# The last third of a kernel's output on GpSimd, beside the first two on VectorE

### What is the reference?

```python
def rms_norm(x, g):
    y = xf * lax.rsqrt(jnp.mean(xf * xf, axis=-1, keepdims=True) + RMS_EPS)
    return y * g

def merge_branches(x, a_core, b_core, c_core, ga, gb, gc, ...):
    ...
    y = jnp.concatenate([a, b, c], axis=-1) @ w_out
    return x + rms_norm(y, ln_post)
```

### What was edited?

The third part is multiplied and added by GpSimd, with the same two operations, after a wait for VectorE's reciprocal (`yrs_done`). VectorE does the first two parts only. The store of the third part waits for GpSimd's semaphore `y_pool` and stays behind the other two in SyncE's order.

```diff
+        yrs_done, y_pool = sem("yrs_done"), sem("y_pool")
...
                 if kind == "yend":
                     for i, part in enumerate(Y_PARTS):
-                        sync.wait_ge(y_done, i + 1)
+                        if i < len(Y_PARTS) - 1:
+                            sync.wait_ge(y_done, i + 1)
+                        else:
+                            sync.wait_ge(y_pool, 1)
                         sync.dma_start(o["y"][:, part, :], yg[:, part, :]).then_inc(y_out, 16)
...
+                if kind == "yend":
+                    part = Y_PARTS[-1]
+                    n = part.stop - part.start
+                    pool.wait_ge(x_own_in, 16)
+                    for i in range(part.start, part.stop):
+                        evacuated(pool, ("y", i))
+                    pool.wait_ge(yrs_done, 1)
+                    link(pool.tensor_tensor(yg[:, part, :], yg[:, part, :], yrs[:].unsqueeze(1).to_broadcast([P, n, OW]), ALU.mult))
+                    pool.tensor_tensor(yg[:, part, :], yg[:, part, :], x_own[:, part, :], ALU.add).then_inc(y_pool, 1)
...
-                    link(dve.reciprocal(yrs[:], yrs[:]))
-                    for part in Y_PARTS:
+                    dve.reciprocal(yrs[:], yrs[:]).then_inc(yrs_done, 1)
+                    dve.wait_ge(yrs_done, 1)
+                    for part in Y_PARTS[:-1]:
                         n = part.stop - part.start
                         link(dve.tensor_tensor(yg[:, part, :], yg[:, part, :], yrs[:].unsqueeze(1).to_broadcast([P, n, OW]), ALU.mult))
                         dve.tensor_tensor(yg[:, part, :], yg[:, part, :], x_own[:, part, :], ALU.add).then_inc(y_done, 1)
```

### What did one profiled run look like?

The page is one execution under the profiler, slowest core; times in us unless marked ns, Lnnn a source line. Parts: engine busy times, 40 slices in busy tenths (PEclk is TensorE's granted clock), DMA queues, the critical chain, the costliest instruction groups (busy, mean ns, idle before and its releaser), DMA issues.

```text
span 239.3 us, 4487 instructions; the slowest of 8 cores (237.4 to 239.3 us)
## 1 busy us (share of the span) xinstructions
PE 229.9 (96%) x1768; PEld 208.3 (87%) x1768; DVE 173.5 (72%) x341; ACT 125.2 (52%) x184; POOL 42.0 (18%) x29
## 2 busy tenths in 40 slices
PE   8999999999999999999999999998999999999980
PEld 8999979989998689999988698994898886899970
DVE  0469999994797889899988767984793733583426
ACT  2669956103645677523575697238926219754120
POOL 0000001055003240743503005002504400000000
PEclk9999999999999999999999999999999999999996
DMA  4888946632350247467440501710571670059702
GB/s 94 287 267 304 326 124 191 262 97 92 100 164 3 88 123 247 149 210 165 99 167 0 158 20 27 232 41 0 177 177 49 203 279 3 0 189 276 267 1 89
DMA packets 13001, 34.39 MB, mean 144 GB/s; under 512 B 2356, under 2 KB 5172, under 8 KB 12980
## 3 DMA queue, kind: packets, MB, share of 16 engines
q1 hardware_dynamic: 10532, 25.62, 33.3%
q0 software_dynamic: 2304, 8.39, 11.2%
q10 hardware_dynamic: 144, 0.10, 0.5%
HBM read 33.02 MB, written 1.08 MB: 142 GB/s over the span
## 4 chain that ended last, share of the span: by engine, by line
PE 86%; DMA 4%; ACT 3%; DVE 3%; SPq 1%; issue 1%; ACTq 0%
PE ps L1278 16%; PE ps L1279 15%; PE ps L1280 15%; PE ps L1357 9%; PE ps L1326 7%; PE ps L1305 6%; DMA x_all<-in_xT 4%; PE ps L1406 4%; PE ps L1459 3%; PE ps L1373 2%; PE ps L1486 2%; PE ps L1419 2%; ACT ti L735 1%; PE ps L1427 1%; PE ps L1286 1%
## 5 line engine op out<-in xcount | busy, mean ns | idle before, releaser
L1278 PE MATMUL ps<-xh,wh 128*128 128x342 f32 x216 | 71.1, 329 | 0.7 <-ACT ti L735 0.4
L1279 PE MATMUL ps<-xl,wh 128*128 128x342 f32 x216 | 69.1, 320 | 0.0
L1280 PE MATMUL ps<-xh,wl 128*128 128x342 f32 x216 | 69.0, 319 | 0.0
L1278 PEld LDWEIGHTS ps<-xh,wh 128*128 128x128 f32 x216 | 40.7, 188 | 5.9 <-issue 5.9
L1279 PEld LDWEIGHTS ps<-xl,wh 128*128 128x128 f32 x216 | 40.7, 189 | 0.0
L1280 PEld LDWEIGHTS ps<-xh,wl 128*128 128x128 f32 x216 | 40.7, 188 | 0.0
L570 POOL TENSOR_TENSOR wl<-wraw,wh 128x1024 fp32r<-128x1024 f32 x9 | 23.6, 2617 | 60.7 <-ACT wh L608 60.6
L1357 PEld LDWEIGHTS ps<-xo,wraw 128*128 128x128 f32 x192 | 22.7, 190 | 1.4 <-issue 1.3
L1357 PE MATMUL ps<-xo,wraw 128*128 128x130 f32 x192 | 23.8, 276 | 0.1
L584 POOL DMA_INDIRECT cbuf<-in_cache_a_k,index x8 | 10.4, 1298 | 51.3 <-DVE index L827 35.3
L608 ACT ACTIVATE wh<-wraw 128x1024 fp32r<-128x1024 f32 x9 | 9.5, 1054 | 18.0 <-DMA wraw<-in_w_in 18.0
(11 more groups left out here) (226 smaller groups left out, 413.6 us busy)
## 6 DMA issues: line engine op xcount, KB each, us to landing
wraw<-in_w_in SPq DMA_DIRECT2D x21, 512.0 KB, 5.6
x_all<-in_xT SPq DMA_DIRECT2D x8, 513.0 KB, 12.1
wo_raw<-in_w_out SPq DMA_DIRECT2D x8, 512.0 KB, 9.8
x_own<-in_x_own SPq DMA_DIRECT2D x1, 520.0 KB, 7.7
av<-in_c_restart SPq DMA_DIRECT2D x1, 513.0 KB, 5.4
wraw<-in_w_in SPq DMA_DIRECT2D x4, 128.0 KB, 7.2
wraw<-in_w_in SPq DMA_DIRECT2D x2, 256.0 KB, 11.7
wraw_first<-in_w_in SPq DMA_DIRECT2D x1, 512.0 KB, 17.2
```

The costliest lines, as they stand in the source:

```text
L1278: pe.matmul(out, wh[i][:, k, :], xh[:, k, cols], start=start, stop=False)
L1279: pe.matmul(out, wh[i][:, k, :], xl[:, k, cols], start=False, stop=False)
L1280: return pe.matmul(out, wl[i][:, k, :], xh[:, k, cols], start=False, stop=stop)
```

### How fast was the old version?

| | before |
|---|---|
| median of three runs | 241.1 us (241.04 to 241.73) |
| profiled execution, slowest core (core 6) | span 239.3 us |
| spans of the 8 cores | 237.4 to 239.3 us |
| TensorE busy | 229.9 us, 96% of the span |
| VectorE busy | 173.5 us, 72% |
| ScalarE busy | 125.2 us, 52% |
| GpSimd busy | 42.0 us, 18% |
| share of the chain that ended last: TensorE | 86% |
| store of a part, issue to landing | 2.0 us for 195 KB (median), 1.7 us for 130 KB |
| issue of one store by SyncE | 0.33 us |

### Did it help?

New time over old: 1.0023, so close to no change.

The changed kernel takes 241.82 us in the median (241.13 to 242.29, 22 runs), the kernel before 241.06 us (240.5 to 243.06, 22 runs). The ratio is 1.0023 with a 95% interval of 1.0013 to 1.0034: the change costs 0.3 to 0.8 us.

The account below looks back on a forecast made before the run. The tail's element-wise work and three stores bound the change. VectorE's 2.25 us plus GpSimd's 1.2 to 1.5 us, in turns, make the third store 0.5 or 0.9 us late; 0.8 us expected: 241.9 us, range 241.2 to 242.5.

Parts of the forecast that it names:

- take turns: Tail after the last matmul: six operations with two SBUF inputs each run one after another, ending near 237.6 against 237.09.
- two rows elsewhere in the trace: Overlaps outside the tail: GpSimd subtraction 4.43 us against 2.40 median, two-column VectorE operation 2.16 us; taken as taking turns.
- GpSimd's own time: Third part in the tail: 0.6 to 0.75 us per 260-column operation, estimated from 2.40 us per 1024 columns.
- its share of the turns: Tail: GpSimd's two operations, 1.2 to 1.5 us, added whole to VectorE's four, 2.25 us, ending near 237.6.
- The order of the stores: SyncE: third store waits behind VectorE's second part's store and follows one issue of 0.33 us later, at 238.0.
- What lies behind the start of the last issue: From last store's issue to kernel end: no term of its own; 0.5 or 0.9 us late issue, 0.8 us expected.
- the case where VectorE's second part comes last: Tail: VectorE's second part pushed to near 237.6, its store issues at 237.65, the third at 238.0: 0.9 us late.
- The way to the other side: Tail: reads interleave between instructions without loss, third store 0.45 us earlier, kernel takes 240.65 us.

### Why was the prediction right, and where it was off?

The prediction said that the two engines would take turns instead of working side by side, that the last store would therefore go out later than before, and that the kernel would take 241.9 us. It takes 241.82 us, 1.0023 times the time before (1.0013 to 1.0034). The mechanism held; the size is right partly by luck, as two terms of the sum were off in opposite directions. The larger chance, 0.54, had been put on slower by more than 0.3%; the measured 0.23% falls within 0.3%, which had 0.42, though its interval reaches past 0.3%.

**The main cause is that VectorE and GpSimd take turns in the tail.** All six operations read two tiles in SBUF. Measured from the first multiplication of the tail (medians over 8 cores), VectorE completes the second part at 3.14 us, where it completed it at 2.25 us before and all three at 3.05. The work taken off VectorE was worth 0.80 us, the turns cost it 0.89. The second cause is the order of the stores: the third part is complete at 2.12 us, but its store is issued behind the second's. With VectorE's operands moved to PSUM, so that each of its operations reads only one tile in SBUF, and GpSimd's work left as it is, the second part is complete at 2.24 us, and the span ends at 5.58 and 5.60 us in two runs, in place of the changed kernel's 6.18 (5.42 before). With the turns left and only the order of the stores changed it ends at 5.62 us, with both mended at 4.81. So either repair alone gives back more than half a microsecond of the span; the last issue ends 0.90 us earlier without the turns and 0.48 us earlier with the other order. With two useless GpSimd operations added to the kernel before, VectorE's six operations end at 3.96 us in place of 3.05, and the kernel is slower by a ratio of 1.0034 (1.0009 to 1.0059). PSUM operands with all the work on VectorE change neither number (2.24 and 3.05 us). The Trainium skill (SBUF — State Buffer, Who interferes with whom) says that a VectorE instruction with two SBUF inputs contends with a GpSimd one that reads SBUF, and that one with at most one SBUF input, outside the two-port modes, does not; these runs agree with both halves: 0.93 us against 0.56 for VectorE's first addition.

**That two rows elsewhere in the trace foretell this was right.** Before the change, a GpSimd subtraction issued during a VectorE scan took 4.43 us instead of 2.40, and a two-column VectorE operation issued during the subtraction took 2.16 us. That subtraction is four times as wide as GpSimd's operations in the tail, and the small ones behave in the same way. One of these rows says more than the prediction took from it: the two-column operation reads only one tile in SBUF, and takes 0.17 us elsewhere (the row gives the least, median and greatest duration in ns).

```profile
L1014 DVE TENSOR_SCALAR hl<-yc x4: 168/170/2156, 114.1 to 213.6; 128x2 f32<-128x2 f32 x4
```

So a single SBUF input does not spare every VectorE operation; it spared the multiplications and additions of 390 columns with their other input in PSUM. What made the difference was not tested.

**GpSimd's own time was right, its share of the turns was too large.** The estimate was 0.6 to 0.75 us for an operation of 260 columns; undisturbed they take 0.69 and 0.73. But the prediction's sum added these whole durations, 1.2 to 1.5 us, to VectorE's 2.25 and put the end of the turns at 3.55 us. It came at 3.14. In the changed kernel GpSimd's first operation ends 0.53 us after VectorE's first, and its second 0.58 us after VectorE's addition, and VectorE's own waiting operations then take 0.43 us, not 0.57: a part of each operation passes while it waits. Two GpSimd operations delay VectorE by 0.89 us. This is the term that was mis-sized, by 0.4 us.

**The order of the stores was right.** The prediction foresaw that VectorE's second part might come last and hold back the third part's store. It does: the third part is complete at 2.12 us, the second at 3.14, and the third's store starts to be issued at 3.55. The prediction put 0.33 us between the starts of the two issues; it is 0.38, and the last issue takes 0.43 us in place of 0.33. With the third part's store ahead of the second's, the last issue ends at 3.50 us in place of 3.98 and the span at 5.62 in place of 6.18.

**What lies behind the start of the last issue was taken to be unchanged, and this hid the first error by luck.** In the case where VectorE's second part comes last, the prediction had the last store issued 0.9 us later than before. Its issue starts 0.48 us later (3.55 us in place of 3.07); the difference is the 0.4 us above. But the span ends about 0.75 us later. From the start of the last issue to the end of the last DMA packet 1.54 us pass in place of 1.37 (every core is within 0.03 us of these medians), 0.10 us of it the longer issue, so the last data is out 0.65 us later. The remaining 0.1 us lies between the last packet and the landing, 0.59 us in the median in place of 0.50; with all the work on VectorE and two parts in PSUM, where no issue moved, it was 0.59 us too, so it can be scatter. The forecast of 0.8 us thus rests on a term that was too large and one that was left out, and they cancel.

**The way to the other side was valued wrongly.** It said that without loss between the engines the third store would leave 0.45 us earlier and the kernel would take 240.65 us. With the turns taken away, the last issue starts 0.42 us earlier than before, so this step was about right, and ends 0.33 us earlier. But the last store lands in 2.4 us in place of 1.85, and the span ends at 5.58 us against 5.42 (5.60 in a second run). The ratios, 1.0001 (0.9973 to 1.0029) and 0.9995 (0.9968 to 1.0021), are too wide to exclude the 0.2% gain; the spans speak against it. Only with the order of the stores changed as well does anything come back: the span ends at 4.81 us, ratio 0.9974 (0.9953 to 0.9995).

Why the last store lands late without the turns stays open, but the traces show where the time goes. The last DMA packet ends at 4.19 us in both runs, against 4.44 before, so the data kept 0.25 us of its lead. From the last packet to the landing 0.88 and 0.94 us pass, against 0.50 before, and this uses the lead up. No simple distance explains it. All three stores are issued within a shorter time in the kernel with the other order (1.41 us against 1.89), and its last one lands in 2.0 us. The small store is issued 0.38 us behind a large one in the changed kernel as well, and lands in 2.1 us. Only the kernel that lands late has both, three stores issued within 1.89 us and 0.38 us between the last two, and no run tests whether that is the reason.

### What carries over to other kernels?

Before giving a part of VectorE's work to GpSimd beside it, look at how many inputs each VectorE operation has in SBUF, and in the trace for a place where the two already overlap: here two such rows, beside a GpSimd operation four times as wide, told the sign of a change of 0.2%. Where the two take turns, most of GpSimd's time is added to VectorE's and not hidden (here 0.89 us of the 1.42 that its two operations take undisturbed); holding one of VectorE's inputs in PSUM removed this at no measurable price in the tail. When the last pieces of work move between engines, set the order of their stores by the order in which they will be complete.

### What did the runs show that I had not expected?

- The engines alternate even when VectorE's next operation is queued without a wait. In the changed kernel GpSimd's addition was issued at 234.92 and VectorE's second multiplication at 235.19, both while VectorE's first addition ran until 235.27; GpSimd went first (to 235.85), then VectorE (to 236.28).
- An operation that waits its turn takes less time afterwards than an undisturbed one takes in all: 0.43 us against 0.57 on VectorE, and 0.53 and 0.58 against 0.69 and 0.73 on GpSimd.
- The time from issue to landing of the last store, 130 KB or 195 KB, varied from 1.8 to 2.45 us in the median of the cores between kernels that differ only in the last two microseconds. It outweighed the 0.33 us by which the end of the last issue moved forward once the turns were gone, and most of what varied (0.50 to 0.94 us) passed after the last packet had been moved.
